# Two-layer backbone with expert layers: more expert weights held outside the ring, the tiles between the layers taken one by one, second gate rows fetched later

## The diff under test

- Expert weights outside the ring: five units (12 to 16) in layer 0, eight (12 to 19) in layer 1, where units 16 to 19 are the first four of w2. They lie in tiles that are idle then, among them the tile of the second gate rows.
- The second gate rows are fetched by GpSimd behind the first group's scatters instead of ahead of all.
- Between the layers each of tiles 0 and 1 is combined, normed and turned by itself. TensorE's order becomes gate product of tile 0, value product of tile 0, then the rotary query product. The weights of the gate and value products are loaded ahead of the expert rows and split first, by ScalarE and VectorE; GpSimd splits no value weights there.
- At the end the mean and root of tile 0 are begun between the two steps of combining tile 1. A one-element square root on ScalarE stands ahead of the combines at both places.

```diff
-            add("hT", 1, t, half)
+    def turned(tiles):
+        for t in tiles:
+            for half in range(2):
+                add("hT", 1, t, half)
+
+    turned([0])
+    add("rg", 0, 0)
+    turned([1])
+    add("rv", 0, 0)
     add("rq", 0)
-    for t in range(2):
-        add("rg", 0, t)
-    for t in range(2, 4):
-        for half in range(2):
-            add("hT", 1, t, half)
-    for t in range(2):
-        add("rv", 0, t)
+    turned([2, 3])
+    add("rg", 0, 1)
+    add("rv", 0, 1)
...
-AHEAD_UNITS = (12, 13, 14, 15)
...
+AHEAD_UNITS = (range(12, 17), range(12, 20))
...
+FIRST_HEAD = (4, 5, 0, 1, 2, 3)
+LATER_HEADS = (0, 1, 4, 5, 2, 3)
...
-        def ahead_unit(i):
-
-            return (hT[:, 0:4, :].rearrange("p k n -> p (k n)"), hT[:, 4:8, :].rearrange("p k n -> p (k n)"),
-                    A(A_SL, UNIT), A(A_YS, UNIT))[i]
+        def ahead_unit(layer, m):
+
+            gate_rows = bc_gate[:, :, :].rearrange("p s d -> p (s d)")
+            turned = [hT[:, 4 * i:4 * i + 4, :].rearrange("p k n -> p (k n)") for i in range(2)]
+            if layer == 0:
+                places = (gate_rows, turned[0], A(A_SL, UNIT), A(A_YS, UNIT), turned[1])
+            else:
+                places = (res[:, 2:4, :].rearrange("p t d -> p (t d)"), A(A_IDLE, UNIT), A(A_SL, UNIT), A(A_YS, UNIT),
+                          gate_rows, A(A_BCB, UNIT), turned[0], turned[1])
+            return places[m - 12]
...
+                def to_ring(m):
+                    n = u0 + ring_place(layer, m)
+                    room(sp, n)
+                    weights(m, unit(n), arrived_s[n % RING])
+
+                def to_place(m):
+                    weights(m, ahead_unit(layer, m), s_ahead[m - 12])
...
+                for m in range(12):
+                    if layer == 0 and m == 8:
+                        rows_kept(range(2))
+                    to_ring(m)
+                if layer == 0:
+                    sp.wait_ge(s_mixed, 4)
+                    to_place(12)
+                    rows_kept(range(2, 4))
+                    done(sp, job("logits", 0))
+                    to_place(13)
+                    to_place(16)
+                else:
+                    done(sp, job("hT", 1, 3, 1))
+                    to_place(12)
+                    done(sp, job("wo", 1, 1, 1))
+                    to_place(13)
+                    sp.wait_ge(s_mixed, 6)
+                    to_place(16)
+                    rows_kept(range(2))
+                    to_place(17)
+                    done(sp, job("logits", 1))
+                    to_place(18)
+                    to_place(19)
+                done(sp, job("table", layer))
+                sp.wait_ge(s_addr, layer + 1)
+                to_place(14)
+                to_place(15)
+                for m in range(12 + len(AHEAD_UNITS[layer]), 3 * EXPERTS):
+                    to_ring(m)
 
             def overflow(layer):
                 S = SLOTS[layer]
...
             overflow(0)
...
             for h in range(R_HEADS):
                 j = 12 + 6 * h
-                columns(w_in_o, split_unit(j), R_QK * h)
-                columns(w_in_o, split_unit(j + 1), D + R_QK * h)
-                if h == 0:
-                    load_results(0)
+                if h:
+                    columns(w_in_o, split_unit(j), R_QK * h)
+                    columns(w_in_o, split_unit(j + 1), D + R_QK * h)
                 for m in range(2):
                     columns(w_in_o, split_unit(j + 2 + m), 2 * D + R_HEADS * R_V + R_V * h + 256 * m)
                 for m in range(2):
                     columns(w_in_o, split_unit(j + 4 + m), 2 * D + R_V * h + 256 * m)
+                if h == 0:
+                    load_results(0)
+                    columns(w_in_o, split_unit(j), R_QK * h)
+                    columns(w_in_o, split_unit(j + 1), D + R_QK * h)
             for m in range(8):
                 rows(w_out_o, split_unit(OUT_J + m), 256 * m)
             moe_stream(1, U_MOE1)
...
                     gather(0, p)
...
                     store_mod_rows(11)
-                second_gate(layer)
                 for g in range(GROUPS):
                     if g + 1 < GROUPS:
                         for p in range(PACKS[layer]):
                             gather(g + 1, p)
                     for p in range(PACKS[layer]):
                         scatter(g, p)
+                    if g == 0:
+                        second_gate(layer)
                 rows_out_after(pool, layer)
 
...
-            low_values(0)
...
+            high_weights(14, 15, 16, 17)
+            act.activation(warm[:, :], const("ones")[:, 0:1], ACT.Sqrt)
+            weigh_first(0, 0)
+            weigh_first(0, 1)
+            mean_squares([0], None, combined(0))
+            roots(0, 1)
+            weigh_first(0, 2)
+            mean_squares([1], None, combined(0))
+            roots(1, 2)
+            turn_rows(1, [0])
+            weigh_first(0, 3)
+            turn_rows(1, [1])
             high_weights(12, 13)
-            for t in range(3):
-                weigh_first(0, t)
-            mean_squares(range(2), None, combined(0))
-            roots(0, 2)
-            weigh_first(0, 3)
-            turn_rows(1, range(2))
-            high_weights(14, 15, 16, 17)
             mean_squares(range(2, 4), None, combined(0))
...
-            silu_gate(0)
+            silu_gate(0, [0])
+            keep_values(0, [0])
             turn_rows(1, range(2, 4))
-            keep_values(0, range(2))
+            silu_gate(0, [1])
+            keep_values(0, [1])
...
             overflow(1)
+            act.activation(warm[:, :], const("ones")[:, 0:1], ACT.Sqrt)
...
+            turn_rows(1, [0])
+            rows_ready([0])
+            ret_g(0, [0])
+            turn_rows(1, [1])
+            ret_v(0, [0])
+            rows_ready([1])
             ret_q(0)
-            ret_g(0)
             turn_rows(1, range(2, 4))
-            ret_v(0, range(2))
+            ret_g(0, [1])
+            ret_v(0, [1])
...
+            def mean_with_eps(a, b):
 
                 ms_count[0] += b - a
                 root_count[0] += 1
                 dve.wait_ge(s_ms, ms_count[0])
                 ts(stat[:, 0, a:b], stat[:, 0, a:b], 1.0 / D, EPS, ALU.mult, ALU.add).then_inc(s_rstd, 1)
+
+            def reciprocal_roots(a, b, begun=False):
+
+                if not begun:
+                    mean_with_eps(a, b)
                 dve.wait_ge(s_root, root_count[0])
...
+            low_weights(14, 15, 16, 17)
+            combine(0, 0)
+            both_experts(0, 1)
+            mean_with_eps(0, 1)
+            gate_experts(1)
+            reciprocal_roots(0, 1, begun=True)
+            normed(1, 0)
+            add_experts(1)
+            both_experts(0, 2)
+            mean_with_eps(1, 2)
+            turn_rows(1, 0)
+            reciprocal_roots(1, 2, begun=True)
+            normed(1, 1)
+            gate_experts(2)
+            add_experts(2)
+            turn_rows(1, 1)
             low_weights(12, 13)
-            combine(0, 0)
-            combine(0, 1)
-            reciprocal_roots(0, 2)
-            normed(1, 0)
-            normed(1, 1)
-            turn_rows(1, 0)
-            turn_rows(1, 1)
-            combine(0, 2)
-            low_weights(14, 15)
             combine(0, 3)
             reciprocal_roots(2, 4)
             normed(1, 2)
...
...
             combine(1, 0)
-            combine(1, 1)
+            both_experts(1, 1)
+            mean_with_eps(0, 1)
+            gate_experts(1)
+            reciprocal_roots(0, 1, begun=True)
+            add_experts(1)
+            dve.wait_ge(s_fin_g, 16)
             for t in range(2):
-                reciprocal_roots(t, t + 1)
-                if t == 0:
-                    dve.wait_ge(s_fin_g, 16)
+                if t:
+                    reciprocal_roots(t, t + 1)
                 stt(A(A_Y[t] + D, D), res[:, t, :], stat[:, 2, t:t + 1], A(A_SQUARES, D), ALU.mult, ALU.mult
                     ).then_inc(s_fin, 1)
```

More of the change, by code:

```diff
@@ L197, in plan_jobs @@
     experts(0)
-    for t in range(2):
-        for half in range(2):
-            add("hT", 1, t, half)
-    add("rq", 0)
-    for t in range(2):
-        add("rg", 0, t)
-    for t in range(2, 4):
-        for half in range(2):
-            add("hT", 1, t, half)
-    for t in range(2):
-        add("rv", 0, t)
+    def turned(tiles):
[6 more added lines that the diff above has]
+    add("rv", 0, 0)
+    add("rq", 0)
+    turned([2, 3])
+    add("rg", 0, 1)
+    add("rv", 0, 1)
     for h in range(R_HEADS):
@@ L238, with ring_place, unit_at @@
 JOBS = plan_jobs()
-AHEAD_UNITS = (12, 13, 14, 15)
[L243 to L253, removed]
+AHEAD_UNITS = (range(12, 17), range(12, 20))
+MOE_UNITS = tuple(3 * EXPERTS - len(units) for units in AHEAD_UNITS)
+def ring_place(layer, m):
+    return m if m < AHEAD_UNITS[layer][0] else m - len(AHEAD_UNITS[layer])
+def unit_at(layer, r):
```

(105 more changed lines are left out.)

## What the kernel has to compute

```python
for layer in range(2):
    hx = modulate(rmsnorm(x, norm1_g[layer]), sh1, sc1)    # x: 256 x 1024
    hc = modulate(rmsnorm(s_ctx, norm1_g[layer]), csh1, csc1)  # context: 256 x 1024
    y, yc = even_mixer(...) if layer == 0 else odd_mixer(...)  # yc only in layer 0
    x = x + g1 * y
    x = x + g2 * hier_moe(modulate(rmsnorm(x, norm2_g[layer]), sh2, sc2), ...)
    # layer 0 does the same for s_ctx
return rmsnorm(x, final_g)

def hier_moe(h, ...):      # 4 groups of 8 experts, hidden width 256 each
    # a token goes to one group and to the best two experts of it
    for gi in range(4):
        hid = silu(h @ w1[gi]) * (h @ w3[gi])      # w1, w3: 1024 x 2048
        hid = hid by expert * gates
        out = out + hid @ w2[gi]                   # w2: 2048 x 1024

def odd_mixer(h, hc, w_in, ...):   # retention, 4 heads
    q, k, v, g = split(h @ w_in)   # q, k 256 wide and v, g 512 wide a head
    # rotary on q and k, two-way chunked scan y, then
    return (silu(g) * rms(y)) @ w_out
```

## Where the time went without the edit

| quantity | value |
|---|---|
| time, median of 3 runs | 1227.91 us (1227.42 to 1228.0) |
| the profiled execution's own time, and its span | 1224.84 us, 1223.2 us |
| TensorE matmul busy | 954.6 us, 78% of the span |
| VectorE, ScalarE, GpSimd busy | 378.6, 291.3, 155.1 us |
| moved by DMA | 341.42 MB, mean 279 GB/s |
| mean granted clock of TensorE | 0.892 |
| chain that ended last: PE, DMA, DVE | 54%, 33%, 7% |

### One profiled run, no edit

One profiled execution on the slowest core, in us unless ns is written; L12 is line 12 of the kernel. 1 busy time (PEld: TensorE's weight loads), 2 busy tenths in 40 slices (PEclk: granted clock), 3 DMA queues, 4 the chain that ended last, 5 costly groups with the idle time before them and its releaser, 6 DMA issues.

```text
span 1223.2 us, 14785 instructions
## 1 busy us (share of the span) xinstructions
PE 954.6 (78%) x6182; PEld 622.2 (51%) x6182; DVE 378.6 (31%) x685; ACT 291.3 (24%) x449; POOL 155.1 (13%) x172
## 2 busy tenths in 40 slices
PE   4899998889759986877368999999997476565650
PEld 2577775444447543433157787878776332212210
DVE  2752135543631020100476624242625210100004
ACT  4511224421202020101262443434511010101002
POOL 2401013300030201000123020202200110000000
PEclk9999999999959999999878999999997586857765
DMA  9947778990479999999760624242575799999963
GB/s 339 315 158 274 272 276 307 375 415 17 185 266 401 378 420 419 421 421 420 282 201 8 207 71 136 71 136 95 168 292 225 272 421 420 421 420 421 421 273 126
DMA packets 89852, 341.42 MB, mean 279 GB/s; under 512 B 11132, under 2 KB 36216, under 8 KB 63544
## 3 DMA queue, kind: packets, MB, share of 16 engines
q1 hardware_dynamic: 78024, 314.86, 66.1%
q0 software_dynamic: 11760, 25.59, 6.4%
HBM read 336.05 MB, written 16.94 MB: 289 GB/s over the span
## 4 chain that ended last, share of the span: by engine, by line
PE 54%; DMA 33%; DVE 7%; SPq 2%; issue 2%; ACT 2%; POOL 0%; POOLq 0%; DVEq 0%; ACTq 0%
PE bank L1286 39%; DMA ring<-in_moe_w_dram 29%; PE bank L1628 4%; PE bank L1654 4%; PE bank L1315 3%; PE bank L1292 3%; DMA arena<-h_d,gidx 2%; DMA ring<-in_ada_w_dram 1%; DMA arena<-y_d 1%; SPq L597 1%; PE bank L1449 1%; DVE stat L1855 1%; SPq L662 1%; DMA y_d<-arena,sidx 0%; ACT hT L1081 0%
## 5 line engine op out<-in xcount | busy, mean ns | idle before, releaser
L1628 PE MATMUL bank<-ring,arena 128*64 128x256 f32 (+1 forms) x1920 | 198.2, 445 | 68.2 <-DMA ring<-in_moe_w_dram 66.2
L1628 PEld LDWEIGHTS bank<-ring,arena 128*64 128x64 f32 (+1 forms) x1920 | 102.8, 136 | 164.7 <-DMA ring<-in_moe_w_dram 110.9
L1654 PE MATMUL bank<-ring,arena 128*64 128x512 f32 (+1 forms) x512 | 104.7, 733 | 54.1 <-DMA ring<-in_moe_w_dram 53.8
L1286 PE MATMUL bank<-ring_parts,hT_parts 128*128 128x512 f32 x352 | 128.4, 394 | 2.5 <-DVE arena_parts L2339 2.5
L1286 PE MATMUL bank<-hT_parts,ring_parts 128*128 128x512 f32 (+1 forms) x288 | 106.7, 371 | 0.0
L1924 DVE TENSOR_TENSOR ring_parts<-ring,ring_parts 128x2048 fp32r<-128x2048 f32 x36 | 81.1, 2289 | 50.6 <-ACT ring_parts L1000 50.6
L1000 ACT ACTIVATE ring_parts<-ring 128x2048 fp32r<-128x2048 f32 x44 | 82.2, 1906 | 56.6 <-DMA ring<-in_w_in_e_dram 44.4
L1286 PE MATMUL bank<-bc_gate_parts,ring_parts 128*128 128x512 f32 (+1 forms) x288 | 89.5, 378 | 7.6 <-DVE hT_parts L1915 5.2
L1286 PE MATMUL bank<-ring_parts,arena_parts 128*128 128x512 f32 x288 | 94.5, 391 | 0.0
L1654 PEld LDWEIGHTS bank<-ring,arena 128*64 128x64 f32 (+1 forms) x512 | 31.2, 145 | 121.3 <-issue 120.6
L1292 PE MATMUL bank<-con,arena 128*128 128x128 f32 x336 | 52.2, 319 | 50.6 <-DVE arena L1894 28.3
(11 more groups left out here) (217 smaller groups left out, 1039.0 us busy)
## 6 DMA issues: line engine op xcount, KB each, us to landing
ring<-in_moe_w_dram SPq DMA_DIRECT2D x184, 1024.0 KB, 26.1
ring<-in_ada_w_dram SPq DMA_DIRECT2D x48, 1024.0 KB, 15.8
ring<-in_w_in_o_dram SPq DMA_DIRECT2D x24, 1024.0 KB, 7.8
ring<-in_w_in_e_dram SPq DMA_DIRECT2D x12, 1024.0 KB, 15.2
ring<-in_w_out_o_dram SPq DMA_DIRECT2D x8, 1024.0 KB, 6.2
arena<-y_d SPq DMA_DIRECT2D x6, 1024.0 KB, 8.1
ring<-in_w_out_e_dram SPq DMA_DIRECT2D x4, 1024.0 KB, 21.2
arena<-mod_rows_d POOLq DMA_DIRECT2D x4, 1024.0 KB, 8.7
```

What stands on the lines that cost most here:

```text
L1286: ins = pe.matmul(where, stationary, moving, start=(start and i == 0), stop=(last and i == len(pairs) - 1))
L1628: ins = pe.matmul(bank(n)[S * i:S * (i + 1), c:c + HIDDEN], A(A_XGT + p * D + k * P + S * i, S), moe_unit(layer, m0 + 2 * k + w)[:, HIDDEN ...
L1654: ins = pe.matmul(bank(n)[S * i:S * (i + 1), :], A(A_HIDT + p * 256 + k * P + S * i, S), moe_unit(layer, m0 + 2 * KC + per * p + i)[:, D * ...
```

## On the chip

Run time went down by 0.79%.

The changed kernel takes 1218.54 us (median of 4 runs, 1217.16 to 1220.03) beside 1227.95 us: a ratio of 0.9921, 95% interval 0.9907 to 0.9936. Measured again later it took 1216.04 us beside 1227.06 us, a ratio of 0.9905 (0.989 to 0.9921). It is 9 to 11 us faster; 21 us were forecast.

A forecast was written before the change was run, and what follows sets the result against it. Both expert stages were taken as bound by the weight stream. 1227.9 - 10 (layer 1's units) - 2 (layer 0's unit) - 8 (gap) - 1 (end) = about 1207 us, 8 in 10 between 1201 and 1216.

The forecast's parts named there:

- Four more expert units outside the ring in layer 1: Layer 1's experts: each unit takes 2.49 us off a weight stream that ends the stage, 10 us for four.
- The gap between the layers: Between the layers: an earlier retention start, no 8.76 us VectorE instruction and TensorE filled by a value product, together 8 us.
- to take idle DMA time as free: Ahead of layer 1's experts: slices at 292, 225 and 272 GB/s leave room for four more units.
- tile 0 by itself and its gate product first: Between the layers: with tile 0 normed and turned alone, retention products start at about 620 us instead of 626.72.
- the two more weight units ahead of the rows: Load queue between the layers: standing ahead of the expert rows, they may cost 1 to 2 us of the earlier start.
- the small VectorE instruction of 8.76 us: Between the layers: its 8.76 us go, because GpSimd no longer splits a weight unit in this gap.
- Layer 0's fifth unit: Layer 0's experts: one more unit gains at most 2.5 us, counted as 2 because the stream starts less full.
- the move of the second gate rows: Second gate rows' load: moving it is worth nothing by itself.
- The end: End of the kernel: the table load leaves the chain, counted as 1 us.
- The table load of 1.28 us: End of the kernel: this load leaves the chain, 1 us gained.

## Looking back

### Why the prediction was wrong on the size

The forecast was 1207 us, 21 less than before; measured were 9 and 11 us less, so the direction was right. The largest single part of the gain comes from the four more expert units outside the ring in layer 1: with them its expert stage takes 211.45 us, without them 220.02. The forecast was short by 5.4 us in the gap between the layers, by 4.8 in layer 0's experts and by 4.4 in this term. The terms:

- **Four more expert units outside the ring in layer 1: forecast 10 us, worth 5.6.** With four units there instead of eight, and all else as in the changed kernel, the kernel took 1222.33 us, 0.9948 of the kernel before, where the changed kernel took 0.9921 and 0.9905. By these ratios the four units are worth 3.3 to 5.3 us, and all the rest together 6.4. By the profiles the stage from its first expert product to the last w2 group took 220.02 us instead of 211.45, so 8.6 us of the 4 x 2.49 counted were gained in the stream. In that stage the DMA moved 88.37 MB with four units outside and 84.07 with eight, which is 10.2 us less at 421 GB/s; the other 1.6 us came back as unused DMA time, which lies at the start of the stage, where the next ring load is issued 2.0 us behind TensorE's first expert product (975.32, 973.33). And 3.0 us were given back ahead of the stage (320.18 us instead of 317.21). The step that failed was to take idle DMA time as free. With the extra units the DMA runs at 420 GB/s from 940 to 950 us, without them at 328. The store of the normed rows stands behind them, is 5.17 us on the chain and delays the first gather by 1.3 us. The second gather lands 10.80 us behind its issue, without them within 9.2, and the first expert product comes 1.9 us later behind the gathers.
- **The gap between the layers: forecast 8 us, got 2.6.** From the issue of layer 0's last scatter to the turn of tiles 2 and 3 it takes 51.40 us instead of 54.04. The first step, tile 0 by itself and its gate product first, was right: from the rows' request to the first retention product it takes 21.06 us instead of 27.28. Two things took that back. First, the two more weight units ahead of the rows, put at 1 to 2 us, cost 3.5 us, since they stand ahead of the scatter too, and the rows can't be asked for before it has landed: 6.20 us behind its issue instead of 2.69. With only two of the four units ahead it was 2.67 us, with VectorE splitting beside it all the same, and the kernel took 1211.81 us. The Trainium skill (DMA: Bandwidth & Descriptors, Queues, rings and completion order) has a semaphore increment land only after every earlier write of that DMA engine, across its queues; the trace agrees, in the changed kernel with the scatter's bytes moved by 606 us and its landing at 607.9 behind a trickle of 22 to 33 GB/s. Second, the forecast let the small VectorE instruction of 8.76 us simply go. It went, but in the new order VectorE idled for 5.05 us until TensorE had made tile 0's gate product and turned tile 1, and only then split the query weights for 4.48 us, with tiles 2 and 3 behind. With those splits ahead of tile 1's turn the idle time was 0.73 us, the turn of tiles 2 and 3 came 4.0 to 4.3 us sooner behind the first retention product, and the kernel took 1211.39 us.
- **Layer 0's fifth unit: forecast 2 us gained, the stage became 2.8 us longer.** The unit itself is worth 1.8 us, near the forecast (231.57 us without it to the last w2 group, 229.73 with it). The failing step was to put the move of the second gate rows at nothing: behind the first group they stand in a full stream, and that costs 2.56 us. With the rows fetched ahead of the groups again, and the unit that lay in their tile put elsewhere, it took 229.01 us instead of 231.57, both with four units. Another 1.7 us are the last 16 products, 5.37 us instead of 3.67; the granted clock in 2 us of them was 0.50 and in the profile of before 1.00. In layer 1 the same move brings 1 MB into the stage: the DMA moved 84.07 MB there, 3.1 MB less than before (87.18) and not 4.2, and the stage became 7.27 us shorter and not 8.6. There the move about pays for itself: with four units outside as before, the stage was 1.3 us longer (220.02, 218.72) and the stretch ahead 1.9 us shorter (317.21, 319.06). The likely reason is that the gathers no longer share the DMA with the gate rows; from the first gather's issue to the first expert product it took 13.26 us, before 15.07.
- **The end: forecast 1 us, got 2.0** (34.63 to 32.62 us from the last w2 group on). The table load of 1.28 us left the chain, as forecast. The Trainium skill (ScalarE: Activation LUTs, What ACT_TABLE_LOAD costs) gives about 1283 ns for the load itself, and the trace agrees. Some 0.6 us more came from shorter last products (6.61 to 6.04 us).
- **Not forecast: 2.25 us lost before layer 0's experts,** all of it by 267 us, and ahead of the first load that the change moves. Five of the six other profiles of changed kernels lose 0.4 to 1.9 us there and one gains 1.0. The granted clock does not settle it: from 20 to 40 us it was 0.81 in the changed kernel and 1.00 in the profile of before, but 1.00 in the repeated profile too, which lost 1.6 us all the same. Whether the loss belongs to the changed program or to the one quick profile of before stays open.

By stretches the profiles differ by +2.25 us (up to layer 0's experts), +2.75 (layer 0's stage), +3.51 (landing of its last scatter), -6.22 (to the first retention product), +0.07 (to the turn of tiles 2 and 3), +1.12 (to layer 1's experts), -7.27 (layer 1's stage) and -2.01 (the end). That adds up to -5.80 us, the difference of the spans. The medians of the timed runs differ by 9.4 us. The 3.6 us between lie in the profiled executions: that of before was 3.1 us quicker than its median, that of the changed kernel 0.5 us slower, so no stretch shows them.

### What to carry to other kernels

An idle stretch of the DMA ahead of a full stream is worth filling, but only up to what the next small transfer on the critical path needs: a row store, gather or scatter behind prefetched megabytes lands late, and whoever waits for its landing pays. When an engine's work is reordered, follow each engine's own queue through the new order; a stall taken out on one can come back as an idle wait in front of the same consumer. Moving a 1 MB load into a full stream can cost its whole transfer time (2.56 us in layer 0 here), even if nobody waits for it.

### What the runs showed of the hardware

- A scatter whose bytes had moved was counted as landed some 2 us later, behind a trickle of 22 to 33 GB/s, about one DMA engine's rate (an estimate: 421 / 16 = 26). The delay followed the number of megabyte loads queued before it: 5.8 to 6.3 us from issue with four retention units ahead (six profiles), 2.67 us with two (two profiles).
- The same 16 products at the end of layer 0's experts took 3.67 us in one profile and 5.01 to 5.37 us in the seven others, after about 3 us of waiting for the last unit in both cases. The clock granted to TensorE went with it: in the one profile it stayed at 1.00, in the seven it fell to 0.50 for about 3 us (columns: window, its length, busy us of PE, PEld, DVE, ACT and POOL, granted clock, DMA share, GB/s), in the changed kernel:

```profile
596.00:598.00 2.00, 2.00 (x7) 0.67 (x5) 0.00 (x0) 0.21 (x1) 0.00 (x0) 0.50 0.95 309
```

and in the kernel before:

```profile
592.00:594.00 2.00, 2.00 (x12) 0.85 (x10) 0.00 (x0) 0.49 (x1) 0.00 (x0) 1.00 0.29 104
```

0.50 is the level of 1.2 GHz, 1.00 that of 2.4 GHz.
